# Eight projection units of the first mixer as three fp32r products, with the row table filled in the feed-forward stages

**Trace summary.** How to read it: one execution, slowest core, us unless ns; L and a number is a source line. 1 busy time by engine, 2 the same in 40 slices (tenths; PEclk the granted TensorE clock), 3 DMA queues, 4 the chain that set the end, 5 groups by cost and what they waited for, 6 DMA issues and landing times.

```text
span 2104.0 us, 26546 instructions
## 1 busy us (share of the span) xinstructions
PE 2074.0 (99%) x10430; PEld 1714.8 (82%) x10430; DVE 1410.8 (67%) x1166; ACT 1199.3 (57%) x1110; POOL 82.4 (4%) x142
## 2 busy tenths in 40 slices
PE   9999999999999999999999999999999999999998
PEld 8758889878888758889877888888888888888877
DVE  1555545754444745442746888888888988888897
ACT  1454444653423634432544778777777778777674
POOL 1000000100000000000002100000000000000100
PEclk9999999999999999999999999999999999999999
DMA  8326555665556226556434999999999999999997
GB/s 281 122 100 206 193 181 160 220 211 189 186 188 197 100 90 220 185 188 219 139 101 179 412 379 398 371 388 378 374 385 371 391 358 403 373 391 376 377 406 282
DMA packets 211787, 561.22 MB, mean 267 GB/s; under 512 B 10557, under 2 KB 67998, under 8 KB 211566
## 3 DMA queue, kind: packets, MB, share of 16 engines
q1 hardware_dynamic: 204224, 530.61, 69.8%
q0 software_dynamic: 5552, 28.84, 3.7%
q10 hardware_dynamic: 1934, 0.67, 0.1%
HBM read 553.27 MB, written 16.25 MB: 271 GB/s over the span
## 4 chain that ended last, share of the span: by engine, by line
PE 93%; DVE 2%; ACT 2%; DMA 1%; issue 1%; POOL 0%; DVEq 0%; ACTq 0%; SPq 0%
PE ps L2168 14%; PE ps L2170 14%; PE ps L2169 14%; PE ps L530 10%; PE ps L648 5%; PE ps L650 5%; PE ps L649 5%; PE ps L551 4%; PE ps L689 3%; PE ps L691 3%; PE ps L690 3%; PE ps L612 3%; PE ps L2221 1%; PE ps L675 1%; DMA ring<-in_moe_w_gate 1%
## 5 line engine op out<-in xcount | busy, mean ns | idle before, releaser
L2164 DVE TENSOR_TENSOR ring_r<-ring,ring_r 128x2048 fp32r<-128x2048 f32 x336 | 753.4, 2286 | 104.4 <-ACT ring_r L2159 104.1
L2159 ACT ACTIVATE ring_r<-ring 128x2048 fp32r<-128x2048 f32 x336 | 629.2, 1913 | 83.3 <-DMA ring<-in_moe_w_gate 56.7
L2168 PE MATMUL ps<-ring_r,arena_r 128*128 128x512 f32 x1344 | 530.4, 395 | 1.5 <-DVE arena_r L2422 1.1
L2170 PE MATMUL ps<-ring_r,arena_r 128*128 128x512 f32 x1344 | 524.3, 390 | 0.0
L2169 PE MATMUL ps<-ring_r,arena_r 128*128 128x512 f32 x1344 | 524.2, 390 | 0.0
L332 DVE TENSOR_TENSOR ring_r<-ring,ring_r 128x2048 fp32r<-128x2048 f32 x112 | 256.4, 2292 | 210.1 <-ACT ring_r L323 210.0
L323 ACT ACTIVATE ring_r<-ring 128x2048 fp32r<-128x2048 f32 x112 | 214.1, 1914 | 188.9 <-DMA ring<-in_ffn_w_up 80.6
L2170 PEld LDWEIGHTS ps<-ring_r,arena_r 128*128 128x128 f32 x1344 | 252.7, 188 | 54.0
L2168 PEld LDWEIGHTS ps<-ring_r,arena_r 128*128 128x128 f32 x1344 | 252.8, 188 | 52.9 <-issue 1.3
L2169 PEld LDWEIGHTS ps<-ring_r,arena_r 128*128 128x128 f32 x1344 | 252.8, 188 | 50.7
L530 PE MATMUL ps<-arena,ring 128*128 128x128 f32 (+1 forms) x1440 | 223.5, 315 | 1.4 <-ACT arena L376 1.4
(11 more groups left out here) (383 smaller groups left out, 1858.8 us busy)
## 6 DMA issues: line engine op xcount, KB each, us to landing
ring<-in_moe_w_gate SPq DMA_DIRECT2D x115, 1024.0 KB, 6.6
ring<-in_moe_w_up SPq DMA_DIRECT2D x112, 1024.0 KB, 6.8
ring<-in_moe_w_down SPq DMA_DIRECT2D x112, 1024.0 KB, 5.9
ring<-in_ffn_w_gate SPq DMA_DIRECT2D x33, 1024.0 KB, 5.1
ring<-in_ffn_w_up SPq DMA_DIRECT2D x33, 1024.0 KB, 5.1
ring<-in_ffn_w_down SPq DMA_DIRECT2D x33, 1024.0 KB, 5.0
ring<-in_attn_w_in SPq DMA_DIRECT2D x24, 1024.0 KB, 5.5
ring<-in_hgrn_w_in SPq DMA_DIRECT2D x16, 1024.0 KB, 5.5
```

Of the source, the lines that this page charges most:

```text
L2159: nc.scalar.activation(unit_parts(k)[0], ring[:, slot_of(k), 0:2048], ACT.Copy).then_inc(m_hi, 1)
L2164: nc.vector.tensor_tensor(low, ring[:, slot_of(k), 0:2048], high, ALU.subtract).then_inc(m_lo, 1)
L2168: nc.tensor.matmul(out_, x[:, 0, f, :], w[0], start=first, stop=False)
L2170: return nc.tensor.matmul(out_, x[:, 0, f, :], w[1], start=False, stop=last)
```

**Old kernel.**

| what | value |
|---|---|
| runs, median | 2104.97 us |
| profiled execution, its own time | 2105.47 us |
| its span in the trace | 2104.0 us |
| PE busy | 2074.0 us, 99% of the span |
| PEld, DVE, ACT busy | 82%, 67%, 57% |
| POOL busy | 4% |
| granted TensorE clock, mean | 0.998 of full speed |
| chain that ended last | PE 93%, DVE 2%, ACT 2%, DMA 1%, issue 1% |

**Task.**

```
def attention_mixer(h, w_in, rel_bias, w_out):
    proj = h @ w_in                      # 256x1024 @ 1024x3072
    part_a, part_b = proj[..., :3 * A_W], proj[..., 3 * A_W:]
    ...
    out_a = chunked_relpos_attention(qa, ka, va, rel_bias)   # 8 heads, softmax with a bias
    out_b = stick_breaking_attention(qs, ks, vs)             # 8 heads, weights from a reversed running sum
    return jnp.concatenate([out_a, out_b], axis=-1) @ w_out

def recurrent_mixer(...):
    ...
    _, hs = lax.associative_scan(combine, (a, u), axis=1)
    return (hs.astype(h.dtype) * gate) @ w_out
```

**Patch.** Mixer A: units 4 to 11 become split units, so TensorE does three fp32r products for each raw one. ACT first rounds the whole normed input into `HTh` (page 2), and DVE writes its rest twice, once to page 6 for unit 4 and once in place on page 1, after units 0 to 3 have read it. The eight roundings and eight subtractions of the weights are spread between the steps of the heads. Because page 2 now stays in use, the scores of the last four heads move to page 7, which the first four heads have used, behind a new wait for `a_t`.

Mixer R: out-projection unit 2 becomes raw, so only unit 3 is split. Its rounding on ACT moves ahead of the wait for the mixer's result. The decay's Exp moves behind the Sqrt and signals per half.

Row table: the nine fills move from mixers R, E and G into the three feed-forward stages. Each waits until the first gate unit of chunk 1, 2 or 3 has been used, so they come one per chunk.

The semaphore counts of all split activations are now taken from the table `split_at`.

```diff
-                         + [(c, "F") for c in (0, 512, 256, 768)] + several("H", 1024, 2))
+                         + [(c, "F") for c in (0, 512, 256, 768)] + several("H", 1024, 2), tuple(range(4, 12)))
...
-        R_out = project_out(a["rg_w_out"][0], raw=2)
+        R_out = project_out(a["rg_w_out"][0], raw=3)
...
+        def by_tokens_split(pe, u, bank, xh, xl, ts=(0, 1)):
+
+            wh, wl = (v.rearrange("p (k n) -> p k n", k=KT) for v in (slot_hi(u), slot_lo(u)))
+            for t in ts:
+                o = bank[:, t * 256:(t + 1) * 256]
+                for kt in range(KT):
+                    nc.tensor.matmul(o, xh[:, t, kt, :], wh[:, kt, :], start=(kt == 0), stop=False)
+                    nc.tensor.matmul(o, xh[:, t, kt, :], wl[:, kt, :], start=False, stop=False)
+                    mm = nc.tensor.matmul(o, xl[:, t, kt, :], wh[:, kt, :], start=False, stop=(kt == KT - 1))
+            return mm
...
-        A_sc = [four(page(i)) for i in (7, 10, 11, 2)]
+        A_sc = [four(page(i)) for i in (7, 10, 11, 7)]
+        A_lows = [page_r(i).rearrange("p (t k n) -> p t k n", t=TT, k=KT) for i in (6, 1)]
...
             for m in range(4):
+                if m < 2:
+                    pe.wait_ge(s_ol, split_at["A tokens"] + m)
...
             norm_scalar(act, 0)
+            act.wait_ge(s_hth, 4)
+            act.wait_ge(s_htl, 4)
+            nc.scalar.activation(HTh, HTf, ACT.Copy).then_inc(s_oh, 2)
...
-            for j in range(6):
-                evac(j)
+            unit_high = lambda j: highs_to(act, A_plan[j][1])
+            evac(0)
+            unit_high(4)
+            evac(1), evac(2)
+            unit_high(5)
+            evac(3)
+            unit_high(7)
+            evac(4)
+            unit_high(8)
+            evac(5)
+            unit_high(9)
             softplus(0)
-            evac(6), evac(7)
+            evac(6)
+            unit_high(10)
+            evac(7)
             weights(0)
             turned(0), turned(1)
             softplus(1)
+            unit_high(11)
             evac(8)
...
+            unit_low = lambda j: lows_to(dve, A_plan[j][1])
+            dve.wait_ge(s_oh, split_at["A tokens"])
+            nc.vector.tensor_tensor(A_lows[0], HTf, HTh, ALU.subtract).then_inc(s_ol, 1)
+            unit_low(4)
             columns_vector(dve, step)
             params_first(dve, step)
+            dve.wait_ge(*used(A_plan[3][1]))
+            nc.vector.tensor_tensor(A_lows[1], HTf, HTh, ALU.subtract).then_inc(s_ol, 1)
+            unit_low(5)
...
-            for n in range(2, 4):
-                act.wait_ge(r_y, n + 1)
-                nc.scalar.activation(R_split[0][:, 2 * n - 4:2 * n - 2, :], R_y[:, 2 * n:2 * n + 2, :], ACT.Copy).then_inc(s_oh, 1)
+            highs_to(act, R_out[3][0])
+            act.wait_ge(r_y, 4)
+            nc.scalar.activation(R_split[0][:, 2:4, :], R_y[:, 6:8, :], ACT.Copy).then_inc(s_oh, 1)
             highs_to(act, R_out[3][0] + 1)
...
-                if k % 2 == 0:
-                    for b in range(3 * (k // 2 - 1), 3 * (k // 2)):
+                if k in (1, 3, 5):
+                    for b in range(3 * (k // 2), 3 * (k // 2) + 3):
+                        pool.wait_ge(*used(FFN[k // 2][0][b % 3 + 1, 0]))
                         pool.dma_start(rows_by_slot[b * SEQ:(b + 1) * SEQ, :], a["x"][0]).then_inc(m_rows, 16)
```

More of the change, by code:

```diff
@@ L201, in build @@
         s_x = sem("s_x")
+        unsplit = ("E tokens", "G tokens")
         s_oh = sem("s_oh")
         s_ol = sem("s_ol")
+        split_at, count = {}, 0
+        for part, n in (("A tokens", 2), ("A out", 4), ("R tokens", 1), ("R conv", 4), ("R out", 1), ("E tokens", 1), ("G tokens", 1),
+                        ("G out", 2)):
+            if part not in unsplit:
+                split_at[part] = count + 1
+                count += n
         s_g = sem("s_g")
@@ L531, in by_columns, with by_columns_split @@
             return mm
-        def by_columns_split(pe, u, bank, xh, xl):
+        def by_columns_split(pe, u, bank, xh, xl, fs=(0, 1)):
             wh, wl = (v.rearrange("p (k n) -> p k n", k=KT) for v in (slot_hi(u), slot_lo(u)))
-            for f in range(2):
+            for f in fs:
                 o, cs = bank[:, f * SEQ:(f + 1) * SEQ].rearrange("p (t n) -> p t n", t=TT), slice(f * P, f * P + P)
@@ L955, in half @@
             def half(j, part):
-                unit_tensor(pe, A_plan, j, A_banks, part)
+                unit_tensor(pe, A_plan, j, A_banks, part, (HTh, A_lows[j > 4]))
             def scores(m):
@@ L990, in values @@
                 if m >= 6:
-                    pe.wait_ge(s_ol, m - 5)
+                    pe.wait_ge(s_ol, split_at["A out"] + m - 6)
                 elif m >= 2:
@@ L1259, in gates @@
             def gates(u):
[L1260 removed]
+                pe.wait_ge(s_ol, split_at["R conv"] + u)
                 for j in (2 * u, 2 * u + 1):
@@ L1280, in project_split @@
                 unit_tensor(pe, R_plan, j, R_banks, x_split=R_tokens)
-            pe.wait_ge(s_ol, 5)
+            pe.wait_ge(s_ol, split_at["R tokens"])
             project_split(3)
@@ L1342, in R_scalar @@
                 ins.then_inc(r_tau, 1)
-            for j in range(KT):
-                ins = nc.scalar.activation(R_a[:, j, :], R_r[:, j, :], ACT.Exp, scale=decay_scale[:, j:j + 1])
-            ins.then_inc(r_exp, 1)
             for h in range(2):
@@ L1348, in R_scalar @@
                 nc.scalar.activation(halves_of(R_u, h), halves_of(R_u, h), ACT.Sqrt).then_inc(r_mult, 1)
+            for h in range(2):
+                for j in range(4 * h, 4 * h + 4):
+                    ins = nc.scalar.activation(R_a[:, j, :], R_r[:, j, :], ACT.Exp, scale=decay_scale[:, j:j + 1])
+                ins.then_inc(r_exp, 1)
             for j in range(4, 8):
                 unit_scalar(act, R_plan, j, R_banks, R_gate[:, 2 * (j - 4):2 * (j - 4) + 2, :], ACT.Gelu_apprx_tanh)
-            for n in range(2, 4):
-                act.wait_ge(r_y, n + 1)
-                nc.scalar.activation(R_split[0][:, 2 * n - 4:2 * n - 2, :], R_y[:, 2 * n:2 * n + 2, :], ACT.Copy).then_inc(s_oh, 1)
+            highs_to(act, R_out[3][0])
+            act.wait_ge(r_y, 4)
+            nc.scalar.activation(R_split[0][:, 2:4, :], R_y[:, 6:8, :], ACT.Copy).then_inc(s_oh, 1)
             highs_to(act, R_out[3][0] + 1)
@@ L1412, in R_vector @@
                                             R_gate[:, 2 * n:2 * n + 2, :], ALU.mult).then_inc(r_y, 1)
-            for n in range(2, 4):
-                dve.wait_ge(s_oh, 8 + n)
-                nc.vector.tensor_tensor(R_split[1][:, 2 * n - 4:2 * n - 2, :], R_y[:, 2 * n:2 * n + 2, :],
-                                        R_split[0][:, 2 * n - 4:2 * n - 2, :], ALU.subtract).then_inc(s_ol, 1)
+            dve.wait_ge(s_oh, split_at["R out"])
+            nc.vector.tensor_tensor(R_split[1][:, 2:4, :], R_y[:, 6:8, :], R_split[0][:, 2:4, :], ALU.subtract).then_inc(s_ol, 1)
             lows_to(dve, R_out[3][0] + 1)
```

38 lines of the change are left out of this document (22 added, 16 removed).

**Effect.** New time over old: 0.9942, so faster.

The changed kernel takes 2092.4 us, the median of four runs (2090.89 to 2094.62), against 2105.11 us of the kernel before beside it. The ratio is 0.9942, with a 95% interval of 0.9928 to 0.9956, so it is faster by about 0.6%. The forecast was 2092.0 us. The profiled execution took 2093.63 us with a span of 2091.7 us, so the span is 12.3 us shorter than before; the sum on record had 13.0 us.

What follows compares the result with a forecast made beforehand. TensorE's own work was taken to bound mixer A, and a 3.39 us wait for DVE plus lower clock the end of R. Savings of 9.6 (A) and 3.4 us (R), fills at nothing, gave 2104.97 - 13.0 = 2092.0 us, range 2090.5 to 2094.5.

Steps and rivals of the forecast that it cites:

- Cost of a split unit: Mixer A: a split unit takes 5.76 us against 7.11 raw, so eight units save 10.8 us.
- Waits of PE in A: Mixer A: PE waits about 0.7 us before each of `turn(0)` and `turn(2)`, leaving a gain of 9.6 us.
- the chain to `turn(0)`: Mixer A: ACT and DVE steps from the scores of heads 2 and 3 take 16.9 us, PE's own work 16.2.
- The lower bound: Mixer A: gain falls to 0.4 us if subtractions of units 8 to 11 stood on the chains, 8.3 us more.
- Unit 4 and unit 5: Mixer A: both ready before PE, covers 0.7 and 0.5 us; unit 4's input rounding delays the first evacuation at most 3.1.
- the raw unit's price: Mixer R's out-projection: raw unit 3.52 us per token half, split pass 2.98, so raw unit 2 costs 1.07 us more.
- The landing by 406 us: Mixer R: if unit 3's weights land by 406 us, its subtraction ends at 410.5, 2.1 us ahead of PE.
- Row table in the feed-forward: Feed-forwards: one fill per chunk stays hidden, cover 11.6 us against 10.6; the nine fills were costed at nothing.
- The chains of A: Rival, mixer A: each of two chains 2.5 us longer, A gives 4.6 us, time 2097.0 us; chance 0.14.
- R's stall: Rival, mixer R: the stall stays as unit 3's load shares engines with gain loads; R costs 1.1, time 2096.5; chance 0.12.
- fills did not hold back the weights: Rival, feed-forwards: fills delay weight landings, PE waits 2.4 us nine times, time 2113.6 us; chance 0.03.
- the pitch was 120 and not 109 ns: Rival, mixer A: 109 ns per matmul by the skill page's gap saves 15.0 us before waits, time 2090; chance 0.05.

**Why the prediction was right.**

- **Cost of a split unit: too small.** I took 48 x 0.120 = 5.76 us from matmuls in the middle of a run. A whole unit took 5.95 and a half 3.04 to 3.06 (72.33 to 75.37), since a run of split matmuls between fp32 ones has a first step of 0.20 to 0.22 us and mostly a last one of 0.21. The eight units saved some 9.4 us, not 10.8 (9.23 us and an added wait of about 0.2).
- **Waits of PE in A: too large.** I had 0.7 us at each of two turns and found some 0.2. The walk through the chain to `turn(0)` was good, 16.9 us forecast and 71.65 - 54.88 = 16.8 found; what was wrong was the other side, where PE's own work took some 0.4 us more than 16.2. The two errors are one: slower units use up the wait. That is why 9.6 came out as 9.23. The chain's end was confirmed by the step put on it, which cost 1.89 us of its 2.29. The lower bound was summed wrongly: 9.6 less the 8.3 us named there is 1.3, not 0.4. Nothing else hangs on it.
- **Unit 4 and unit 5.** The unit 5 cover was good: low half ready at 47.2 us (44.89 + 2.28), PE there at 48.08. For unit 4 the delay of 3.1 us that I feared was 0.47. ACT issued its row loads from 24.04 us on, while the rounding ran from 24.02 to 25.93.
- **R: right sign, mis-sized.** I forecast 3.4 us with an upper bound of 4.0; it was 4.23. The term that was off is the raw unit's price, "7.03 / 2 = 3.52 us per token half". That row counts the tail of its last matmul. From start to start three raw units take 402.70 - 392.80 = 9.90 us in the first half and 416.16 - 405.87 = 10.29 in the second, so the six take 20.2 us and not 21.1; the turn and the two split passes took 6.80 us, as forecast (6.75). The difference of raw and split was sized well: the second half, which had held one wait of 0.21 us, went from 13.37 us of work to 13.92, 0.55 us more, and I had 0.54. What the bound left out is that wait, which went too.
- **R: the reason was half right.** I gave the new place of unit 3's rounding as what lets the stall go. Undoing it together with the new order of the Exp cost 0.16 us in R and 0.47 behind it. What carries the gain is unit 2 raw together with the fills moved out: without the one, R's other edits undone too, a stall of 3.38 us was left, and without the other 3.46. The landing by 406 us, on which the forecast set its condition, was this second part, and I had it as an edit worth nothing.
- **Row table in the feed-forward: right.** No wait of PE for a weight in the middle of one, even with three fills at once. The two waits at the starts, 1.57 and 0.28 us, had been there before.
- **Not in the sum: the expert layer's clock.** It gave back about 1.6 us in the profiled execution, and in another it gave nothing back. From the forecast 13.0 us to the 12.3 of the span it is -0.37 in A, +0.83 in R, +0.47 at the second feed-forward and -1.6 here. That the median lay within 0.4 us of the forecast is in part luck, since these nearly cancel.
- **The rivals.** The chains of A did not set a slower pace, R's stall did not stay, fills did not hold back the weights, and the pitch was 120 and not 109 ns.

**What to carry to other kernels.**

Price a run of matmuls from the start of its first to the start of what follows, in the row that is to be replaced and in the one that replaces it: a merged row's duration holds a tail, and a pitch from the middle of a run leaves out its ends. Where two edits both stand before one wait, an edit that looks free may be half of the gain; put each back alone before saying which one worked. A time that moves by a few us between executions may be a stretch of lower clock far from the change; look for it before giving the difference to an edit. And such a stretch ahead of a wait may cost nothing, where it only uses up the wait.

**What the runs showed that was not expected.**

- The granted clock at the start of the expert layer was lower for 3.4 us before, for 6.8 us in the changed kernel's first profile and not at all in its second, with the same instructions and nearly the same waits. What decides it stays open.
- Three fills beside the weights made one gate load land 13.6 us after its issue, though it was issued 4.5 us after the last of them. In the changed kernel, with one fill at a time, PE waited for no load in the middle of a feed-forward.
